# A two-block transformer kernel: blocks as the stationary side, norm gaps, scan end and last store reordered

### Which function is being tuned?

```python
def rmsnorm(x, g, eps=1e-6):
    xf = x.astype(jnp.float32)
    y = xf * lax.rsqrt(jnp.mean(xf * xf, axis=-1, keepdims=True) + eps)
    return (y * g.astype(jnp.float32)).astype(x.dtype)

def nsa_compress(kraw, pos, w1, b1, w2):
    b, g, s, dh = kraw.shape
    ch = kraw.reshape(b, g, s // CMP_STRIDE, CMP_STRIDE, dh)
    blk = jnp.concatenate([ch[:, :, :-1], ch[:, :, 1:]], axis=3) + pos
    hid = jax.nn.gelu(jnp.einsum('bgnld,ldh->bgnh', blk, w1) + b1)
    return hid @ w2                       # 2 groups x 15 blocks, 32 x 64 -> 128 -> 64

# ssd_chunked, one direction
    y = (jnp.einsum('bclsg,bclsgr,bcsgrp->bclgrp', cb, lmat, xc)
         + jnp.einsum('bclgn,bcgrpn,bclgr->bclgrp', cc, h_in, jnp.exp(cs)))

# second_block, per layer
        xl = xl + mod_l[2] * o_l
        xl = xl + mod_l[5] * sq_relu_mlp(modulate(xl, norm_mlp_g[l], mod_l[3], mod_l[4]), w_mlp1[l], w_mlp2[l])
    return rmsnorm(xl, final_norm_g)
```

### Which lines change?

There are five edits. (1) In the compression network the blocks, padded from 30 to 32 columns with zeros, become the stationary side and the first weights the moving one; the partial sums land in four groups of 32 rows, ScalarE copies them out, and a product with a stacking matrix adds the four groups and turns the result. `Bv` moves from the fill of step 1 into that of step 0. (2) The first sums of a norm stand inside the last product ahead of it. (3) In a gap `ada_rows` comes first, then the last sums, then half of the second `ada_rows`, the product with the diagonal, and the other half. (4) At the end of the first scan the exponentials of the last group's first decays come after the gating instead of before it, and two pieces of the attention head move behind `outputs(g, 1)`. (5) The third of the four output stores is issued by ScalarE instead of SyncE.

```diff
-FILL = {0: (("c0", "c1"), ("par0", "B01", "B23", "mlp", "Bk", "cmp")), 1: (("Bv",), ()),
+FILL = {0: (("c0", "c1"), ("par0", "B01", "B23", "mlp", "Bk", "hid", "Bv", "cmp")),
@@ constants
+    c[:, C_STK:C_STK + 32] = p[:, None] % 32 == np.arange(32)[None]
@@ SyncE, output
-                sp.wait_ge(out_a, t + 1)
-                sp.dma_start(out[0, t * P:(t + 1) * P, 0:512], ogt[:, t, 0:512]).then_inc(out_d, 16)
+                if t == 0:
+                    sp.wait_ge(out_a, 1)
+                    sp.dma_start(out[0, 0:P, 0:512], ogt[:, 0, 0:512]).then_inc(out_d, 16)
@@ ScalarE, keep
                 elif x == "mlp":
+                    copy(hsum[:, 0, :], b[:, 0:P])
+                    last = copy(hsum[:, 1, :], PS[5][:, 0:P])
+                elif x == "hid":
@@ ScalarE, decays is split into below and raised
                     copy(btm[:, :], PS[6][:, :]).then_inc(ssd[l, "btm"], 1)
                     if more:
-                        decays(g, 0)
+                        below(g, 0)
+                    if more or l == 0:
+                        raised(g, 0)
                     decays(g, 1)
...
                         if g == NG - 2:
-                            decays(NG - 1, 0)
+                            below(NG - 1, 0)
+                            if l:
+                                raised(NG - 1, 0)
@@ ScalarE, end
+            act.wait_ge(out_a, 2)
+            act.dma_start(out[0, P:S, 0:512], ogt[:, 1, 0:512]).then_inc(out_d, 16)
@@ TensorE, product
+                        if inside is not None and k == inside[0]:
+                            inside[1]()
                         last = mm(dst, w[:, c, 0:m], rhs(k), start=k == 0, stop=k == total - 1)
@@ TensorE, norm gaps (statistic is split into first_sums and last_sums)
                 l, u = GAP[ph]
-                statistic(ph, m)
                 ada_rows(l, u)
+                last_sums(ph, m)
+                ada_rows(l, u + 1, range(2))
                 pe.wait_ge(n_dg, NORMS[ph] + 1)
                 mm(PS[3][:, 0:n], ones, diag[:, 0:n // P, :].rearrange("p a b -> p (a b)"), start=True, stop=True)\
                     .then_inc(n_bc, 1)
...
-                ada_rows(l, u + 1)
+                ada_rows(l, u + 1, range(2, 4))
@@ TensorE, compression
                     for j in range(32):
+                        q = 32 * (j % 4)
                         for n in range(2):
-                            last = mm((b if n == 0 else PS[5])[:, 0:30], w1c[64 * n:64 * n + 64, j, :],
-                                      blk[64 * n:64 * n + 64, j, :, :].rearrange("p g n -> p (g n)"),
-                                      start=j == 0, stop=j == 31)
+                            last = mm((b if n == 0 else PS[5])[q:q + 32, 0:P], blk[64 * n:64 * n + 64, j, :],
+                                      w1c[64 * n:64 * n + 64, j, :], start=j < 4, stop=j >= 28)
+                elif x == "hid":
+                    evicted("mlp")
+                    pe.wait_ge(in_c, 16)
+                    for n in range(2):
+                        last = mm((b if n == 0 else PS[5])[:, 0:30], hsum[:, n, :], cst[:, C_STK:C_STK + 30],
+                                  start=True, stop=True)
@@ TensorE, the last product ahead of a norm, one of six such places
-                product([("wout1", 1, t)], PS[4 + t][:, 0:S], lambda k: mix1[:, k, :])
+                product([("wout1", 1, t)], PS[4 + t][:, 0:S], lambda k: mix1[:, k, :],
+                        inside=(6, first_sums("wout1", 4)) if t == 3 else None)
@@ TensorE, last group of the scan
                         if not more:
-                            next(head0)
-                            next(head0)
                             states(g, 2)
                         outputs(g, 1)
...
-                        for _ in range(2 if l == 0 else 4):
+                        for _ in range(4):
                             next(head0)
@@ VectorE
+            V.memset(blk[:, :, 30:32], 0.0).then_inc(set_z, 1)
```

More of the change, by code:

```diff
@@ L37 @@
 C_ID, C_UP, C_LO, C_ONE, C_PERM = 0, 128, 256, 384, 512
-C_COS, C_SIN, C_CMP, C_SEL = 640, 896, 1152, 1182
-C_END = 1186
+C_COS, C_SIN, C_CMP, C_SEL, C_STK = 640, 896, 1152, 1182, 1186
+C_END = 1218
 PARAM_ROWS = {
@@ L332, in build @@
         hid1, = carve(BIG, (FC1, S))
-        (qkA, vA, qB, kB, vB, SC, PT, blk, hidk, hidv, kcmp, vcmp, w2c, posT, gate1, cols, c8, Pc, PTc, onehot) = carve(
-            TMP, (2, 2, S), (2, 2, P), (4, S), (2, S), (2, 2, P), (3, 2, T), (2, 2 * T), (32, 2, 15), (2, 15),
-            (2, 4, 32), (15,), (2, HD), (2, HD), (32,), (2, 24), (3, 12), (4, 2, 8), (2, 2, 4, 32), (2, 2, P), (LINE,))
+        (qkA, vA, qB, kB, vB, SC, PT, blk, hidk, hidv, kcmp, vcmp, w2c, posT, gate1, cols, c8, Pc, PTc, onehot, hsum) = carve(
+            TMP, (2, 2, S), (2, 2, P), (4, S), (2, S), (2, 2, P), (3, 2, T), (2, 2 * T), (32, 32), (2, 15),
+            (2, 4, 32), (15,), (2, HD), (2, HD), (32,), (2, 24), (3, 12), (4, 2, 8), (2, 2, 4, 32), (2, 2, P), (LINE,), (2, P))
         xw = SC[:, 1:3, :, :].rearrange("p s h n -> p s (h n)")
@@ L730, in keep @@
                 elif x == "mlp":
+                    copy(hsum[:, 0, :], b[:, 0:P])
+                    last = copy(hsum[:, 1, :], PS[5][:, 0:P])
+                elif x == "hid":
                     kb, vb = (prmT[:, 0, span(PARAM_ROWS[n][1], 1)] for n in ("kb1", "vb1"))
                     A(flat(hidk), b[:, 0:30], ACT.Gelu_apprx_tanh, bias=kb)
-                    act.wait_ge(set_z, 1)
+                    act.wait_ge(set_z, 2)
                     last = A(hidv[:, :, :, 0:15], PS[5][:, 0:30].rearrange("p (g n) -> p g n", g=2).unsqueeze(2)
@@ L787, in _ @@
             act.drain()
-            act.wait_ge(set_z, 2)
+            act.wait_ge(set_z, 3)
             A(cact[:, :, 2:4], prmT[:, 0, 96:112].rearrange("p (m c) -> p c m", m=2), ACT.Silu)
@@ L842, in decays, with below @@
                 def decays(g, i):
+                    below(g, i)
+                    raised(g, i)
+                def below(g, i):
                     ch = order[i]
@@ L852, in decays, with raised @@
                         last.then_inc(ssd[l, "below"], 1)
+                def raised(g, i):
+                    ch = order[i]
+                    c = n_ch * g + i
                     for d in range(2):
@@ L1021, in give, with product @@
                 last.then_inc(slot_used[number[key] % SLOTS], 1)
-            def product(keys, dst, rhs, m=P, chunks=KC, ready=None):
+            def product(keys, dst, rhs, m=P, chunks=KC, ready=None, inside=None):
                 k, total = 0, chunks
@@ L1044, in token_major, with ada_rows @@
                 return last
-            def ada_rows(l, u):
+            def ada_rows(l, u, js=range(4)):
                 n, second = 6 * l + u // 2, u % 2
@@ L1050, in ada_rows @@
                     pe.wait_ge(ada_kept, n - 1)
-                for j in range(4):
+                for j in js:
                     tile(("ada", l, u, j))
@@ L1087, in ada_columns, with first_sums, of, last_sums @@
                 last.then_inc(ada_cols, 1)
[L1089 to L1094, removed]
+            def first_sums(ph, m):
+                def of():
+                    pe.wait_ge(n_acc, NORMS[ph] + 1)
+                    for j in range(m):
+                        mm(PS[6 if ph == "f21" else 3][:, j:j + 1], ssum[:, j * P:(j + 1) * P], cst[:, C_ONE:C_ONE + 1],
+                           start=j == 0, stop=False)
+                return of
+            def last_sums(ph, m):
+                pe.wait_ge(n_sq, 8 * NORMS[ph] + 8)
                 for j in range(m):
[L1096 to L1099, removed]
+                    last = mm(PS[6 if ph == "f21" else 3][:, j:j + 1], xnT[:, KC - 1, j * P:(j + 1) * P],
+                              cst[:, C_ONE:C_ONE + 1], start=False, stop=j == m - 1)
                 last.then_inc(n_col, 1)
@@ L1205, in piece @@
                     pe.wait_ge(in_w, 64)
+                    pe.wait_ge(set_z, 1)
                     for j in range(32):
+                        q = 32 * (j % 4)
                         for n in range(2):
-                            last = mm((b if n == 0 else PS[5])[:, 0:30], w1c[64 * n:64 * n + 64, j, :],
-                                      blk[64 * n:64 * n + 64, j, :, :].rearrange("p g n -> p (g n)"),
-                                      start=j == 0, stop=j == 31)
+                            last = mm((b if n == 0 else PS[5])[q:q + 32, 0:P], blk[64 * n:64 * n + 64, j, :],
[6 more added lines that the diff above has]
+                                  start=True, stop=True)
                 elif x == "cmp":
-                    evicted("mlp")
+                    evicted("hid")
                     for g in range(2):
@@ L1361, in _, with dense @@
                 pass
-            def dense(ph, times, keys_of, dst, rhs, chunks=KC, ready=None, following=None, gapped=None):
```

(17 more changed lines are left out.)

### What did one profiled run look like?

How to read it: one execution, slowest core, us unless ns; L and a number is a source line. 1 busy time by engine, 2 the same in 40 slices (tenths; PEclk the granted TensorE clock), 3 DMA queues, 4 the chain that set the end, 5 groups by cost and what they waited for, 6 DMA issues and landing times.

```text
span 2818.6 us, 30242 instructions
## 1 busy us (share of the span) xinstructions
PE 2782.9 (99%) x11724; PEld 1761.2 (62%) x11724; DVE 1067.6 (38%) x2064; ACT 737.8 (26%) x1709; POOL 315.8 (11%) x326
## 2 busy tenths in 40 slices
PE   8999999999999999999999999999999999999999
PEld 6778885555555666444444444445666677888888
DVE  1432234777776334311234310006667733212101
ACT  1430012665665333000010100004544522101100
POOL 4000000223332111100000000001212222000000
PEclk9999999999999999999999999999999999999999
DMA  9347666334432111233345522226334322467552
GB/s 253 84 126 210 183 191 170 100 95 112 105 102 56 53 53 53 82 90 92 102 139 152 150 82 81 73 73 159 105 105 116 94 68 68 132 185 204 155 153 82
DMA packets 518972, 330.35 MB, mean 117 GB/s; under 512 B 15296, under 2 KB 485680, under 8 KB 518832
## 3 DMA queue, kind: packets, MB, share of 16 engines
q1 hardware_dynamic: 507744, 296.36, 37.2%
q0 software_dynamic: 10784, 31.46, 4.7%
q10 hardware_dynamic: 304, 0.61, 0.1%
HBM read 327.05 MB, written 1.34 MB: 117 GB/s over the span
## 4 chain that ended last, share of the span: by engine, by line
PE 93%; ACT 2%; DVE 2%; PEld 1%; issue 1%; DMA 1%; DVEq 0%; PEldq 0%; ACTq 0%
PE ps L1031 64%; PE ps L1648 6%; PE ps L1504 4%; PE ps L1495 4%; PE ps L1486 3%; PE ps L1470 2%; PE ps L1609 2%; PE ps L1447 1%; PE ps L1632 1%; PE ps L1337 1%; PE ps L1057 1%; PE ps L1621 1%; ACT xnT L683 0%; DMA BIG<-bias_lines 0%; PE ps L1433 0%
## 5 line engine op out<-in xcount | busy, mean ns | idle before, releaser
L1031 PE MATMUL ps<-xnT,W 128*128 128x256 f32 (+1 forms) x3392 | 1108.4, 485 | 2.3 <-DVE TMP L2093 1.6
L1031 PEld LDWEIGHTS ps<-xnT,W 128*128 128x128 f32 x3392 | 640.1, 190 | 433.9 <-issue 373.9
L1031 PE MATMUL ps<-BIG,W 128*128 128x256 f32 (+1 forms) x2464 | 756.3, 468 | 0.0
L1031 PEld LDWEIGHTS ps<-BIG,W 128*128 128x128 f32 x2464 | 467.0, 190 | 283.2 <-issue 243.0
L2093 DVE SCALAR_TENSOR_TENSOR TMP<-ps,prmT,TMP 128x510 f32<-128x510 f32 (+3 forms) x256 | 181.5, 714 | 38.1 <-ACT TMP L828 23.4
L2129 DVE SCALAR_TENSOR_TENSOR TMP<-TMP 128x128 f32<-128x128 f32 x384 | 160.3, 488 | 41.4 <-ACT TMP L856 41.4
L1648 PE MATMUL ps<-xnT,W 128*128 128x512 f32 (+1 forms) x512 | 171.3, 487 | 1.3 <-DVE TMP L2229 1.3
L663 ACT ACTIVATE xnT<-hT 128x512 f32<-128x512 f32 (+1 forms) x48 | 25.0, 522 | 547.7 <-DVE hT L2022 464.3
L2022 DVE SCALAR_TENSOR_TENSOR hT<-ps,modc,hT 128x256 f32<-128x256 f32 x48 | 21.8, 481 | 361.3 <-PE ps L1031 361.3
L1648 PEld LDWEIGHTS ps<-xnT,W 128*128 128x128 f32 x512 | 95.6, 190 | 66.5 <-issue 58.8
L567 POOL DMA_DIRECT2D cs_rows<-BIG x2 | 1.1, 566 | 1177.8 <-DVE BIG L2154 1177.8
(11 more groups left out here) (294 smaller groups left out, 2318.4 us busy)
## 6 DMA issues: line engine op xcount, KB each, us to landing
W<-in_w_in SPq DMA_DIRECT2D x188, 512.0 KB, 3.9
W<-in_w_mlp SPq DMA_DIRECT2D x128, 512.0 KB, 3.9
W<-in_ada_w SPq DMA_DIRECT2D x96, 512.0 KB, 3.7
BIG<-cs_rows POOLq DMA_DIRECT2D x96, 256.0 KB, 4.6
W<-in_w_ssd_o SPq DMA_DIRECT2D x32, 512.0 KB, 3.8
W<-in_w_gate SPq DMA_DIRECT2D x22, 512.0 KB, 5.1
W<-in_w_up SPq DMA_DIRECT2D x22, 512.0 KB, 4.1
W<-in_w_down SPq DMA_DIRECT2D x16, 512.0 KB, 4.1
```

Source lines behind the costliest of these rows:

```text
L1031: last = mm(dst, w[:, c, 0:m], rhs(k), start=k == 0, stop=k == total - 1)
```

### What were the times without the change?

| what | value |
|---|---|
| time, median of 3 | 2820.63 us (2818.97 to 2821.96) |
| profiled execution: its time, its span | 2820.8 us, 2818.6 us |
| TensorE busy | 2782.9 us, 99% |
| VectorE, ScalarE busy | 1067.6 us (38%), 737.8 us (26%) |
| granted TensorE clock, mean | 0.992 |
| share of TensorE in the chain that ended last | 93% |
| start of the four output stores on SyncE | 2814.14, 2814.55, 2815.02, 2815.53 us |

### What was expected?

TensorE, busy 99% of the span, was taken as the bound through its work, waits and clock. Terms of -2.1 - 3.4 - 1.9 - 0.5 = -7.9 us gave 2812.7 us, range 2808.5 to 2817.5 us.

### What happened to the run time?

The edit hardly moved the run time (-0.43%).

The changed kernel takes 2807.37 us (median of five runs, 2802.49 to 2808.21). The kernel before took 2820.63 us (2815.50 to 2821.96 in five runs). The ratio is 0.9957, with a 95% interval of 0.9945 to 0.9968: about 12 us faster.

What follows compares the result with a forecast made beforehand.

Steps and rivals of the forecast that it cites:

- compression term: Compression network: 64 turned products take about 3.5 us instead of 9.1, stacking adds 0.4, a softmax wait 3.1; net -2.1 us.
- scan term: End of the first scan: the waits of 1.08 us and 2.52 us both go; net -3.4 us.
- gaps term: Norm gaps: row products fill the 0.84 us wait, lowered clock shrinks in three wide gaps, against new waits; net -1.9 us.
- store term: Last store: SyncE issues one store fewer before the last; about -0.5 us.
- strongest way to a slower time: Clock dips stay or follow the new waits, compression too, costing 8 us, and filled idle time is given back: 2822 us.

### Why was the prediction right in direction and too small?

The forecast was 7.9 us faster: 2.1 us from the compression, 3.4 us from the end of the first scan, 1.9 us from the norm gaps, 0.5 us from the last store. The change is about 12 us faster (ratio 0.9957, interval 0.9945 to 0.9968). **The main cause is the compression together with the end of the first scan**: with these two edits alone the kernel took 2808.33 us against 2819.81 us before (0.9959), 11.6 us faster, and the whole change beside it 2807.64 us (0.9954).

**The compression term was mis-sized: 2.1 us forecast, 5.1 us measured** with that edit alone (2814.61 us against 2819.15 us, 0.9982, interval 0.9972 to 0.9992, that is 2.3 to 7.9 us; a repeat gave 0.9982). Three things went into it.

- *The products.* The forecast took four at a time, from products that use all 128 rows, and 3.5 us for the 64 products. They took 2.02 us, 32 ns each, because they use only 64 rows: the two halves of the rows work side by side too. With one column group instead of four they took 7.18 us, 112 ns each, half of the 233 ns that a full-size product of 128 columns takes (16 in 3.73 us), and the kernel took 2818.36 us, no faster than before (1.0001, interval 0.9992 to 1.0011). The ratio of 3.6 between 7.18 and 2.02 us is the column groups' share. The Trainium skill, TensorEngine Tiling (Array Packing), Tiling Modes, lists 64 rows by 32 columns as eight tiles that load and multiply independently; the traces agree, as far as these 32 ns show.
- *The clock behind the old products.* The forecast read 9.18 us for them and did not look at the row behind: `Bk`, the input product's piece of keys that follows, took 10.12 us before, 9.42 and 9.49 us in the two other traces with the old products, and 7.14 us after. The granted clock went from 1.00 to 0.50 about half way through the old products, though TensorE counts as busy there all along, and stayed there for some 10 us. With turned products it stays at 1.00, with four column groups and with one. What of the old products lets it fall is open: few moving columns and many weights to load went together in all of them.
- *What was given back.* The forecast moved `Bv`, the input product's piece of values, away from a softmax that it covered. The wait for this softmax was forecast at 3.1 us and is 3.09 us. The spell of half clock behind it was not in the sum: the next three groups take 1.54, 2.08 and 4.77 us, where the trace before has 0.87, 1.13 and 3.72 us for them, 2.7 us more; in the trace with the least it is 1.7 us. With Bv left in its old place the kernel took 2814.17 us (0.9981), no better: a wait of 1.82 us for the activation opens instead, and half clock follows it too, within Bv (6.39 us instead of 3.72 us).

The trace before held one spell at 72 to 79 us that two other traces of the same code lack; from it alone the edit would seem worth 7.1 us, from the others 4.2 to 4.5 us (the stretch from the first compression product to the values product of the fourth step after it goes from 94.2 us to 89.7 to 90.0 us), nearer to the measured 5.1 us. The forecast was made from this one trace.

**The scan term held in its mechanism and was probably low:** 3.4 us forecast, 4.5 us measured alone (2812.45 us against 2819.15 us, 0.9984, interval 0.9975 to 0.9993, that is 2.0 to 7.0 us, which holds 3.4 us too), 5.0 us between the traces before and after. Both waits went (1.08 and 2.52 us), ScalarE's gating now starts at once where it had stood behind two table loads, and the outputs behind the 2.52 us wait, which had run at half clock (2.76 us), take 1.46 us. That last 1.3 us is what the term lacked. It isn't always there: in two of six traces with the old scan end the clock had not fallen, the stretch took 36.3 us instead of 37.6 to 37.9 us, and against the 32.4 to 32.6 us of the new form only some 3.8 us are left.

**The gaps term, 1.9 us, isn't shown in time.** With that edit alone the kernel took 2817.33 us against 2819.15 us, but the ratio is 1.0003 with an interval of 0.9993 to 1.0012 (2.0 us faster to 3.4 us slower), and beside the two main edits it brought, together with the store, 0.7 us between the medians, which the intervals don't tell from nothing. The traces give an estimate of 1.3 to 1.5 us: the gaps are 2.7 us shorter on average, and sums put inside products and at the last norm cost 1.2 to 1.4 us again, of which the forecast had 0.5 us. The mechanism is seen in the traces: the row products (`ada_rows`) after the wait for the last square no longer stretch to 3.54 us. But the old order did not always stretch, and in the gap behind down1, where it always did, new waits took all of it back (15.39 us against 15.39 or 15.40 us). Its gap behind the product wout20 took 7.75 us in two traces, at full clock, and 9.3 to 9.4 us in the five others; the new order took 8.17 or 8.18 us in all three. So without the lowered clock the new order is 0.4 us slower there, through the waits of 0.34 and 1.00 us (0.4 to 0.8 us were forecast), and it wins in this gap only where the clock would have fallen. Where it falls in the old order changes with the execution; what decides that is open. The Trainium skill, TensorE: Matmul & The Clock Gate, Part 1 (The HAM clock gate), says that how many matmuls of one kernel run at the lower clock varies from run to run with the phase of the gate at the kernel's start. Two lengths of one piece of code (7.75 and 9.4 us) would fit that; no run here shows the phase.

**The store term, 0.5 us, failed.** The step that failed was that the last store's issue sets the end. The last issue on SyncE came about 0.5 us earlier relative to the first store, and the end did not: the stores' 1.05 MB leave at some 380 GB/s without a break from the first store on, for some 2.9 us before and after. It wasn't timed alone, but the traces single it out: from the last gap to the end the kernel with the gaps' edit alone took 231.31 us, and with the store's edit beside it 231.32 and 231.33 us.

The strongest way to a slower time, spells of half clock behind the new waits, was real in its first half: one stands behind the softmax wait in every trace of the new form with Bv moved, 1.7 to 2.7 us. It was outweighed by the one behind the old compression products, which went.

### What carries over to other kernels?

Products that use few rows of the array, or few of its columns, can run side by side in it. Check both sides for such packing and count both in the estimate: here products of 64 rows took 112 ns each in one group of 32 columns and 32 ns in four. Before costing a group of small products, read the granted clock in and behind it: their price may stand in the next group's row. And a wait on the busiest engine costs more than its length when the clock falls behind it (here 3.1 us of wait and 1.7 to 2.7 us behind), so take lengths for such a stretch from more than one trace: one trace made the compression edit look like 7.1 us, the others like 4.2 to 4.5 us.

### What did the hardware show beyond that?

- TensorE can count as busy almost throughout and still go to half clock: with products of 30 moving columns and 128 loaded ones, 4.96 of 5.00 us busy at a clock of 1.00, then, through the rest of them and into the next product, 9.37 of 9.60 us at 0.50, with no wait of more than 0.4 us in front.
- A wait of 0.81 us between small transposes at 147 to 154 us was followed by about 10 us at half clock in the trace before and by none in the first trace after, with the same code. In the whole change run again the clock was down there too (0.57 over 150 to 158 us). The spell costs 4.1 us in the trace before, and 2.4 us in the whole change run again, where it was shorter.
- The first of the compression products started between 49.6 and 53.5 us in the ten traces, whatever the kernel. In the first trace after, VectorE's first use of the bias lines, which waits for their DMA, started at 30.28 us, TensorE then waited no longer than 0.4 us, and the next group took 7.13 us; in the whole change run again it started at 32.99 us, TensorE waited 3.51 us, and the next group took 8.81 us. So 3.4 of the 5.3 us between these two executions of one kernel lie ahead of the compression. A difference of 3 us between single runs of such a kernel says nothing of an edit.
